# A third weight place, filler products and an early table load in a mixture-of-experts kernel

**Trace summary.** One profiled execution on the slowest core, in us unless ns is written; L12 is line 12 of the kernel. 1 busy time (PEld: TensorE's weight loads), 2 busy tenths in 40 slices (PEclk: granted clock), 3 DMA queues, 4 the chain that ended last, 5 costly groups with the idle time before them and its releaser, 6 DMA issues.

```text
span 1772.6 us, 17114 instructions
## 1 busy us (share of the span) xinstructions
PE 1400.6 (79%) x6124; PEld 594.6 (34%) x6124; DVE 353.5 (20%) x825; ACT 324.0 (18%) x611; POOL 347.4 (20%) x436
## 2 busy tenths in 40 slices
PE   4999978994788888888884497894888888888883
PEld 1433355443222222222221344553222222222221
DVE  1001465144000000000000414525000000000001
ACT  2002276111111110111110302621101111011110
POOL 2405163001111111111110424500111111111111
PEclk9999999995899998899997799896889999899896
DMA  9788700144999999999994702017799999999991
GB/s 331 277 309 315 271 31 16 68 194 165 361 419 420 418 419 412 419 421 418 417 366 168 243 0 95 1 64 293 280 400 400 416 417 410 406 415 418 395 394 74
DMA packets 96378, 521.06 MB, mean 294 GB/s; under 512 B 15372, under 2 KB 25864, under 8 KB 40272
## 3 DMA queue, kind: packets, MB, share of 16 engines
q1 hardware_dynamic: 80240, 500.19, 70.0%
q0 software_dynamic: 11904, 17.20, 2.9%
q10 hardware_dynamic: 4192, 3.11, 0.6%
HBM read 520.62 MB, written 21.30 MB: 306 GB/s over the span
## 4 chain that ended last, share of the span: by engine, by line
PE 72%; DVE 9%; ACT 7%; issue 5%; DMA 4%; POOL 1%; ACTq 0%; POOLq 0%; SPq 0%; DVEq 0%
PE ps L798 26%; PE ps L810 17%; PE ps L539 6%; PE ps L536 5%; PE ps L722 4%; PE ps L791 3%; DMA wt<-in_ada_w 2%; ACT ar L1082 2%; PE ps L804 2%; PE ps L490 2%; PE ps L602 2%; DVE ar L1553 2%; DVE ar L1556 2%; PE ps L614 1%; ACT ar L1024 1%
## 5 line engine op out<-in xcount | busy, mean ns | idle before, releaser
L798 PE MATMUL ps<-wt,ar 128*64 128x512 f32 x2080 | 465.9, 601 | 2.1 <-ACT ar L1076 2.1
L810 PE MATMUL ps<-wt,ar 128*64 128x512 f32 x1040 | 306.6, 744 | 36.9 <-DVE ar L1556 36.9
L798 PEld LDWEIGHTS ps<-wt,ar 128*64 128x64 f32 x2080 | 153.8, 139 | 302.8 <-issue 300.6
L1552 DVE TENSOR_TENSOR ar<-ar,ps 64x256 f32<-64x256 f32 x65 | 27.5, 423 | 903.4 <-ACT ar L1082 903.4
L1723 POOL COPY idsc<-ids 128x1 uint32 (+1 forms) x64 | 11.7, 183 | 748.2 <-ACT ar L1079 748.2
L810 PEld LDWEIGHTS ps<-wt,ar 128*64 128x64 f32 x1040 | 86.9, 167 | 212.9 <-issue 195.8
L804 PE MATMUL ps<-cf,ar 128*128 128x128 f32 x130 | 34.5, 350 | 145.9 <-DVE ar L1553 145.9
L1076 ACT ACTIVATE ar<-ps 128x512 f32<-128x512 f32 x65 | 38.8, 597 | 480.9 <-PE ps L791 480.9
L539 PE MATMUL ps<-ar,wt 128*128 128x512 f32 (+1 forms) x320 | 119.5, 531 | 2.4 <-DVE ar L1183 2.4
L1079 ACT ACTIVATE ar<-ps 128x512 f32<-128x512 f32 x65 | 38.8, 597 | 446.3 <-PE ps L810 446.3
L536 PE MATMUL ps<-wt,ar 128*128 128x512 f32 x224 | 97.8, 594 | 0.0
(11 more groups left out here) (270 smaller groups left out, 1148.7 us busy)
## 6 DMA issues: line engine op xcount, KB each, us to landing
wt<-in_expert_w_gate SPq DMA_DIRECT2D x65, 2048.0 KB, 10.4
wt<-in_expert_w_up SPq DMA_DIRECT2D x65, 2048.0 KB, 15.1
wt<-in_expert_w_down SPq DMA_DIRECT2D x65, 2048.0 KB, 13.0
wt<-in_ada_w SPq DMA_DIRECT2D x42, 1024.0 KB, 6.9
wt<-in_w_in SPq DMA_DIRECT2D x10, 1024.0 KB, 16.8
wt<-in_w_in SPq DMA_DIRECT2D x4, 2048.0 KB, 15.5
wt<-in_w_out SPq DMA_DIRECT2D x2, 4096.0 KB, 12.8
ar<-in_ada_w SPq DMA_DIRECT2D x6, 1024.0 KB, 16.2
```

The lines of the kernel that those rows point to most:

```text
L798: ins = mm(ps[64 * u:64 * u + 64, q, :], hs[:, q, k % 4, 64 * (k // 4):64 * (k // 4) + 64], wt[:, w0 + u * 4096 + k * 512:w0 + u * 4096 + ...
L810: ins = mm(ps[64 * u:64 * u + 64, 4 + q, :], hidT[:, 2 * (j % 2) + j // 2, :], wt[:, w0 + 8192 + j * D + u * 512:w0 + 8192 + j * D + (u + ...
```

**Timings so far.**

- median of 3 runs: 1778.01 us (1776.35 to 1780.94)
- the profiled execution's own time: 1774.49 us
- its span: 1772.6 us
- TensorE busy with products: 1400.6 us (79%)
- VectorE / ScalarE / GpSimd busy: 353.5 / 324.0 / 347.4 us
- chain that ended last, by engine: PE 72%, DVE 9%, ACT 7%, issue 5%, DMA 4%
- mean granted clock of TensorE: 0.903 of full speed
- DMA while the experts of layer 0 run (470 to 620 us): share 1.01, 419 GB/s

**Task.**

```python
def hier_moe(h, wg, bg, we, be, w_gate, w_up, w_down):
    lg = (h @ wg + bg)
    _, g_idx = lax.top_k(lg, 1)                      # one of 4 groups
    p_grp = jnp.take_along_axis(softmax(lg), g_idx, axis=-1)
    le = (h @ we + be).reshape(T, N_GROUPS, EXPERTS_PER_GROUP)
    le = jnp.take_along_axis(le, g_idx[:, :, None], axis=1)[:, 0]
    w_top, e_top = lax.top_k(softmax(le), TOP_K)     # two of its 8 experts
    w_top = w_top / jnp.sum(w_top, axis=-1, keepdims=True)
    return expert_ffn(h, g_idx * EXPERTS_PER_GROUP + e_top, p_grp * w_top, w_gate, w_up, w_down)

# inside expert_ffn, for the rows xb sent to expert e:
hid = jax.nn.silu(xb @ w_gate[e]) * (xb @ w_up[e])   # 1024 -> 512
y = hid @ w_down[e]                                  # 512 -> 1024
```

**Modification.** A third place for an expert's weights is laid over two regions of the arena `ar` that hold activations and routing scratch before the experts run. Expert e uses place e mod 3. Expert 2's gate and up are requested after the logits and the stores of the routed rows, its down matrix after the overflow list; from expert 3 on, requests wait for expert e-3. TensorE's loop runs six experts an iteration in place of two. The overflow block uses place 2. Products whose result nobody reads, each 128 by 128 by 512 in fp32, are put on TensorE in three spots: 4 ahead of the wait for the one-hot rows, 8 behind the ranks, 4 behind the index tables. ScalarE does one SiLU on a spare column behind the router's exponentials.

```diff
-        s_wgu = [layered(f"s_wgu{q}", 512) for q in range(2)]
-        s_wdn = [layered(f"s_wdn{q}", 256) for q in range(2)]
+        s_wgu = [layered(f"s_wgu{w}", 32 * n) for w, n in enumerate((11, 11, 10))]
+        s_wdn = [layered(f"s_wdn{w}", 16 * n) for w, n in enumerate((11, 11, 10))]
...
+        def place(w):
+            if w == 2:
+                return a_(RH, 8192), a_(EL, 4096)
+            return wt[:, w * SLOT:w * SLOT + 8192], wt[:, w * SLOT + 8192:(w + 1) * SLOT]
...
-                with sp.Fori(1, E // 2) as i:
-                    for q in range(2):
-                        sp.wait_ge(s_gu.h, s_gu.at(l, 2 * i + q - 1))
-                        load_gu(l, 2 * i + q, q, s_wgu[q].h)
-                        sp.wait_ge(s_dn.h, s_dn.at(l, 2 * i + q - 1))
-                        load_dn(l, 2 * i + q, q, s_wdn[q].h)
-
-                sp.wait_ge(s_dn.h, s_dn.at(l, E - 1))
+                sp.wait_ge(s_lg.h, s_lg.at(l, 1))
+                sp.wait_ge(s_h2d.h, s_h2d.at(l, 16 * len(QTL[l])))
+                load_gu(l, 2, 2, s_wgu[2].h)
+                sp.wait_ge(s_ovi.h, s_ovi.at(l, 1))
+                load_dn(l, 2, 2, s_wdn[2].h)
+
+                def refill(i, w):
+                    sp.wait_ge(s_gu.h, s_gu.at(l, 3 * i + w - 2))
+                    load_gu(l, 3 * i + w, w, s_wgu[w].h)
+                    sp.wait_ge(s_dn.h, s_dn.at(l, 3 * i + w - 2))
+                    load_dn(l, 3 * i + w, w, s_wdn[w].h)
+
+                with sp.Fori(1, E // 3) as i:
+                    for w in range(3):
+                        refill(i, w)
+                refill(E // 3, 0)
+                refill(E // 3, 1)
+
+                sp.wait_ge(s_dn.h, s_dn.at(l, E - 2))
...
-                        load_gu(l, e, 0, s_ovw[l])
-                        load_dn(l, e, 0, s_ovw[l])
+                        load_gu(l, e, 2, s_ovw[l])
+                        load_dn(l, e, 2, s_ovw[l])
...
+                def filler(n):
+                    for _ in range(n):
+                        mm(ps[:, 7, :], ident, cf[:, 0:512], start=True, stop=True)
+
                 S = seln(l)
+                filler(4)
                 pe.wait_ge(s_oh.h, s_oh.at(l, 1))
...
                 ins.then_inc(s_rk.h, 1)
+                filler(8)
...
                 ins.then_inc(s_tbm.h, 1)
+                filler(4)
...
-                def expert(i, q, last):
-                    e = 2 * i + q
+                def expert(i, r, last=False):
+                    e = 6 * i + r
+                    q, w = r % 2, r % 3
...
                 A(dv, dv, ACT.Exp).then_inc(s_r4.h, 1)
+                link(A(esk[:, 0:1], epsc[:], ACT.Silu))
```

More of the change, by code:

```diff
@@ L376, in load_gu @@
                 for j, w in enumerate((ew_gate, ew_up)):
-                    sp.dma_start(wt[:, q * SLOT + j * 4096:q * SLOT + (j + 1) * 4096].rearrange("p (u r) -> p u r", u=2),
+                    sp.dma_start(place(q)[0][:, j * 4096:(j + 1) * 4096].rearrange("p (u r) -> p u r", u=2),
                                  one(w, l, e).rearrange("(u p j) n -> p u (j n)", u=2, j=4)).then_inc(s, 16)
             def load_dn(l, e, q, s):
-                sp.dma_start(wt[:, q * SLOT + 8192:(q + 1) * SLOT].rearrange("p (u r) -> p u r", u=2),
+                sp.dma_start(place(q)[1].rearrange("p (u r) -> p u r", u=2),
                              one(ew_down, l, e).rearrange("(u p c) n -> p u (c n)", u=2, c=2)).then_inc(s, 16)
@@ L792, in gather_T, with gate_up @@
                     ins.then_inc(s, 1)
-                def gate_up(q, w0, s):
+                def gate_up(q, w, s):
                     for k in range(KT):
@@ L798, in gate_up @@
                             ins = mm(ps[64 * u:64 * u + 64, q, :], hs[:, q, k % 4, 64 * (k // 4):64 * (k // 4) + 64],
-                                     wt[:, w0 + u * 4096 + k * 512:w0 + u * 4096 + (k + 1) * 512], start=(k == 0), stop=(k == KT - 1))
+                                     w[:, u * 4096 + k * 512:u * 4096 + (k + 1) * 512], start=(k == 0), stop=(k == KT - 1))
                     ins.then_inc(s, 1)
@@ L805, in hid_T, with down @@
                     ins.then_inc(s, 1)
-                def down(q, w0, s):
+                def down(q, w, s):
                     for j in range(4):
@@ L810, in down @@
                             ins = mm(ps[64 * u:64 * u + 64, 4 + q, :], hidT[:, 2 * (j % 2) + j // 2, :],
-                                     wt[:, w0 + 8192 + j * D + u * 512:w0 + 8192 + j * D + (u + 1) * 512], start=(j == 0), stop=(j == 3))
+                                     w[:, j * D + u * 512:j * D + (u + 1) * 512], start=(j == 0), stop=(j == 3))
                     ins.then_inc(s, 1)
-                def expert(i, q, last):
-                    e = 2 * i + q
+                def expert(i, r, last=False):
+                    e = 6 * i + r
+                    q, w = r % 2, r % 3
                     pe.wait_ge(s_gtc.h, s_gtc.at(l, e + 1))
-                    pe.wait_ge(s_wgu[q].h, s_wgu[q].at(l, 32 * i + 32))
-                    gate_up(q, q * SLOT, s_gu.h)
+                    pe.wait_ge(s_wgu[w].h, s_wgu[w].at(l, 64 * i + 32 * (r // 3 + 1)))
+                    gate_up(q, place(w)[0], s_gu.h)
                     if not last:
-                        pe.wait_ge(s_xg[1 - q].h, s_xg[1 - q].at(l, 16 * i + 16 * (q + 1) if q == 1 else 16 * i + 16))
+                        pe.wait_ge(s_xg[1 - q].h, s_xg[1 - q].at(l, 48 * i + 16 * ((r + 1) // 2 + 1)))
                         gather_T(1 - q, xg[:, 1 - q], s_gt.h)
@@ L825, in expert @@
                     pe.wait_ge(s_htc.h, s_htc.at(l, e + 1))
-                    pe.wait_ge(s_wdn[q].h, s_wdn[q].at(l, 16 * i + 16))
-                    if type(i) is not int or i > 0:
+                    pe.wait_ge(s_wdn[w].h, s_wdn[w].at(l, 32 * i + 16 * (r // 3 + 1)))
+                    if type(i) is not int or i > 0 or r > 1:
                         pe.wait_ge(s_y.h, s_y.at(l, e - 1))
-                    down(q, q * SLOT, s_dn.h)
+                    down(q, place(w)[1], s_dn.h)
                 pe.wait_ge(s_xg[0].h, s_xg[0].at(l, 16))
                 gather_T(0, xg[:, 0], s_gt.h)
[L833 to L839, removed]
+                for r in range(6):
+                    expert(0, r)
+                with pe.Fori(1, E // 6) as i:
+                    for r in range(6):
+                        expert(i, r)
+                expert(E // 6, 0)
+                expert(E // 6, 1, last=True)
                 pe.wait_ge(s_y.h, s_y.at(l, E))
@@ L849, in _ @@
                         pe.wait_ge(s_ovw[l], 48 * j + 48)
-                        gate_up(0, 0, s_ov[l])
+                        gate_up(0, place(2)[0], s_ov[l])
                         pe.wait_ge(s_ov[l], 11 * j + 7)
@@ L853, in _ @@
                         pe.wait_ge(s_ov[l], 11 * j + 9)
-                        down(0, 0, s_ov[l])
+                        down(0, place(2)[1], s_ov[l])
         @block.scalar
```

**Forecast.** TensorE bounds the experts; gains come on the critical path ahead of them: 7.2 and 6.4, 13.6 us, less filler overruns of 0.5 and 2 and 1 of clock, sum minus 10, giving 1768 us, 1762 to 1775 in 8 of 10 cases.

**Outcome.** Run time went down by 1.1%.

The changed kernel took 1762.57 us in the median of 20 runs, beside 1779.3 us for the kernel before; the ratio is 0.9893, 95% interval 0.9871 to 0.9915. Against the 1778.0 us that the prediction started from, this is about 19 us less (15 to 23), or 1759 us. The prediction had 10 us less. The ratio leaves out three of the changed kernel's runs (1780.7 to 1781.4 us), which count as slow; with them the two medians are 16.7 us apart.

A forecast was written before the change was run, and what follows sets the result against it.

The forecast's parts named there:

- The path: In the experts, TensorE sets the pace with no wait for weights, and the transfer queue waits for TensorE.
- the transfers only look full at 419 GB/s: In the experts, the DMA looks full at 419 GB/s only because each request follows a product.
- Fillers: Ahead of the experts, 4, 8 and 4 unread products fill TensorE's idle gaps and raise its clock; 7.5 us net.
- first gate and up products: First expert of each layer: 9.82 us against 6.87 later, so 2.5 us gained in each layer.
- table products: Ahead of the experts: 3.73 and 2.02 us at half clock, giving 1.8 and 1.0 us.
- The fear that the fillers would run at half clock throughout: Ahead of the experts: 12 fillers take 20.5 us, each layer loses 6 to 10 us, about 1792 us; slower, chance 0.08.
- 0.85 us for one: Ahead of the experts: 4, 8 and 4 fillers last about 3.4, 6.9 and 3.4 us at full clock.
- the first fillers cost 0.5 us in layer 0 and 2 us in layer 1: First four start at half clock and overrun: 0.5 us in layer 0, 2 us with the eight behind in layer 1.
- The first down products: First expert of each layer: with the hidden transposes they gain 1.2 us in each layer.
- clock lost again while the gather lands: Ahead of the experts: some clock is lost again after the fillers, costing 1 us.
- Table load: First expert: the first SiLU waits 1.28 us for its table; removing this gains 1.3 us in each layer.
- the ring: In the experts, the third weight place brings expert 2's weights sooner but removes no wait; gain nothing.

**Why the prediction came out too small.**

The filler products gave 10 us of the measured 19, and the third place with TensorE's loop of six experts, which the prediction put at nothing, another 7.

**The path.** The prediction held that TensorE sets the pace of the experts and that no product waits for weights. Right: neither the kernel before, nor the changed one, nor the third place alone shows such a wait from 470 to 900 us, in the experts' loop of layer 0, and the transfer queue waits for TensorE. Its remark that the transfers only look full at 419 GB/s was half right: where TensorE did wait for them, with the loop's pauses filled, they carried 420 GB/s, hardly more.

**Fillers.** It sized the gain of the filler products, put on TensorE while VectorE makes the routing tables, by the work that had run at half clock behind them, 11 us in both layers with 3.5 us given back, 7.5 us net. The main cause of the measured outcome is this part: the fillers alone took 1769.3 us beside 1779.9, ratio 0.9944 (0.9923 to 0.9964), 10 us. With them the first gate and up products fell from 9.82 to 8.78 us in layer 0 and from 9.74 to 7.09 us in layer 1, and the table products from 3.73 to 2.02 and from 2.02 to 1.03 us. The fear that the fillers would run at half clock throughout did not come true: the first four take 5.63 us, the next eight 7.11 us, about 0.89 us each, which is full clock. The prediction had 0.85 us for one, but its working does not give that: it took a mean of 0.59 us for one of a filler's two instructions, and these overlap. It had the first fillers cost 0.5 us in layer 0 and 2 us in layer 1; in layer 0 they cost nothing, and in layer 1 they delay the tables by about 1.3 us.

**What was luck.** The fillers with the early table load took 1769.4 us, 10.5 us less (7 to 14), and the prediction's whole sum was 10, but its pieces did not come as written. The first gate and up products gave 3.7 us and not 5. The first down products needed both parts: with the fillers alone they took 5.35 and 5.21 us in the two layers (5.62 and 5.58 before), and only where the table load was gone too, and the pause ahead of the transposes was 2.2 us and not 3.5, did those of layer 0 take 3.65 us; those of layer 1 stayed at 5.35. And the overflow block moved by chance, as far as the runs show: from expert 31's last down product to the overflow's last it took 27.3 us before and 24.2 after, but also 23.6 with the early table load alone and 27.3 with fillers and table load.

**Clock.** The granted clock was 0.50 from 404 to 439 us in the kernel before, while TensorE idled for most of the time. With the fillers it rose to 1.00 during the first four and stayed there until the last four were done. The Trainium skill, "TensorE: Matmul & The Clock Gate", Part 1, says that the clock starts throttled, that activity releases it, and that the point of the release varies from run to run; the traces agree, as the first four fillers took from 4.97 to 6.35 us in the traces of the seven kernels that have them. For clock lost again while the gather lands the prediction took off 1 us. In layer 0 it was more: the clock was 0.62 from 440.9 to 444.0 us, and the first gate and up products took 8.78 us, beside 7.09 in layer 1.

**Table load.** The prediction gave 1.28 us a layer to the load that no longer stands before the first SiLU. The trace shows it gone in both layers. In time it could not be resolved: alone, the ratio was 1.0006 (0.9975 to 1.0036). The Trainium skill, "ScalarE: Activation LUTs", section "What ACT_TABLE_LOAD costs", gives about 1283 ns for the load itself, and the trace agrees with 1.28 us; the about 1380 ns of drain that it adds are not seen here, where the SiLU began 0.01 us behind the load.

**The step that failed.** The prediction said that the ring, the third weight place, removes no wait, and gave it nothing; for the loop of six experts, which came with it, it had no term at all. The two together, put alone into the kernel before, measured 0.9961 (0.9933 to 0.9988), 7 us. Added to the fillers' 10 us it makes 17 of the measured 19. No wait was removed. What moved was the clock: the kernel before ran at a mean granted clock of 0.9008 in 23 runs, the one with the third place at 0.9057 in 12, and inside each kernel 0.001 of clock goes with about 1.4 us. Where the clock bites is in the down products. A block of 16 instructions takes 3.65 us at full clock and 5.35 to 6.3 us when the clock is at half for part of it, behind a pause of 2.2 us and one of 0.6 us in each expert. For experts 1 to 31 they sum to 138.7 to 156.2 us a layer in seven kernels' traces (31 at full clock would be 113), while all else in those experts sums to 334 to 338 us in every one.

**That the pauses cause it was shown by filling them.** With two filler products in each expert's pause of 2.2 us, besides the fillers ahead of the experts and the early table load, all 65 blocks of down products together took 239.1 us, 3.7 us each, against 306.6 in the kernel before, and the granted clock was 1.00 from 470 to 770 us (0.93 before). With the same parts but the loop's pauses unfilled they took 304.4 us. The Trainium skill, "TensorE: Matmul & The Clock Gate", "HAM oscillation — how this bites in real kernels", tells the same of a matmul loop that pauses for transfers; here the pauses are for ScalarE and VectorE.

**What the third place does by itself.** With the pauses filled, TensorE outruns the weights. Then two places took 1755.6 us (1753.6 with the loop of six), with about 1 us of waiting for weights an expert, and three took 1717.9 us. From the first refill to the end of layer 0's experts it was 515.4 us with two places and a loop of six, and 499.1 us with three. So the argument that without a wait there is no gain was sound for the transfers. As far as the runs show, the error was to take a change as neutral because nobody waits for what it changes, while the loop's time hangs on which of its products meet the full clock.

**What stays open.** Whether the 7 us belong to the third place, to the loop of six, or partly to chance. The loop of six with two places measured 0.9968 (0.9938 to 0.9998), nearly as much as with the third place, so that the third place is not shown to give anything while the pauses are unfilled. But of this, 2.4 us are less idle time ahead of the down products, which the third place's kernel does not have. With fillers and the early table load added to the loop of six, the ratio was 0.9905 (0.9868 to 0.9942), which holds both the whole change's 0.9893 and the 0.9941 of fillers and table load alone. With the half clock out of the loop, loops of two and six differ by 1.4 us in layer 0's experts. How a different loop or another place shifts the pattern of down products at half clock was not found.

**What to carry to other kernels.**

Where a loop on TensorE pauses for other engines, look at the duration of equal products one by one: two values (here 3.65 and 5.35 us) can mean that the loop pays for its pauses twice, once in idle time and once in clock. Products with no reader cost nothing in a pause as long as they fit it (in layer 0 they did, in layer 1 they cost 1.3 us), and what they gain ends where the weights become the limit; deeper prefetch pays from there on: with the loop's pauses filled, the third place took the kernel from 1753.6 to 1717.9 us. A single profiled pair cannot size an effect of 10 us in such a kernel: take the pieces from the trace and the total from many runs.

**What the runs showed of the hardware.**

- With pauses as short as 2.2 and 0.6 us in a step of 14.4 to 16.2 us, 37 of the 65 blocks of down products in the kernel before ran in part at half clock.
- The time scatters with the clock. 20 runs of the changed kernel spread over 1751 to 1781 us, with mean granted clocks of 0.926 to 0.908; with the pauses filled and three places, 4 runs spread over 1.2 us. The pauses are not the whole reason: filled, but with two places and the loop of six, 4 runs still spread over 14 us.
- The transfers carried 420 GB/s between 470 and 770 us with the pauses filled and two places, and 417 to 419 GB/s in the kernel before: a DMA share of 1.01 stood in both, though TensorE waited for weights only in the first.
